# Squares of nine half norms added on the vector engine in float32, with one sum on TensorE

## The chip, the cores and the metric

One Trainium2 chip, eight cores. Each core runs the same program on one of the eight sequences of the batch; there is no traffic between cores. The time is the device time in microseconds of the slowest core. The engines are called PE (TensorE, the matmul engine), ACT (ScalarE), DVE (VectorE), POOL (GpSimd, which here multiplies and issues the weight loads) and SP (SyncE, which issues the other loads and stores).

## The reference

Two layers, each with three sub-layers. Every sub-layer is sandwiched between two RMS norms: one on its input, one on its output before the residual add.

```python
for l in range(DEPTH):                       # DEPTH = 2, x: (8, 2048, 1024) float32
    h = rms_norm(x, g_mix_pre[l])
    ...                                      # conv, RG-LRU and dilated attention on h
    y = jnp.concatenate([y_a, y_b, y_c], axis=-1) @ w_out[l]
    x = x + rms_norm(y, g_mix_post[l])
    h = rms_norm(x, g_mem_pre[l])
    mem_n = rms_norm(mem, g_mem_kv[l])
    y = memory_cross_attn(h, mem_n, w_mem_q[l], w_mem_kv[l], w_mem_o[l])
    x = x + rms_norm(y, g_mem_post[l])
    h = rms_norm(x, g_ffn_pre[l])
    u = causal_dwconv(h @ w_up[l], ffn_conv_w[l], ffn_conv_b[l])
    gt, up = jnp.split(u, 2, axis=-1)
    y = (jax.nn.gelu(gt) * up) @ w_down[l]
    x = x + rms_norm(y, g_ffn_post[l])
```

`rms_norm(y, g)` is `y * rsqrt(mean(y*y) + 1e-6) * g`, with the mean over the 1024 channels.

## The kernel before

Channels lie on the 128 partitions, in eight chunks; tokens lie along the free dimension. The 2048 tokens are worked on in two halves of 1024 (`h` = 0 and 1), and a half is two PSUM banks of 512 columns. A core's PSUM has eight banks, so four such pairs. `open_tile` hands out banks in rotation: a new tile takes the next pair that isn't held, and PE waits until that pair's last tile is emptied.

**Products.** An output product (out projection, cross attention's output, down projection) makes eight tiles per half, one for each chunk of 128 output channels: 16 matmuls of 512 columns for the first two, 44 for the down projection (`pe_proj_out`, `pe_y`, `pe_down`). In `act_y`, ACT reads each finished tile twice: a square in bfloat16 into one of the two buffers of `SQY`, and a copy in float32 that also frees the banks.

**Norms.** A half norm is named (layer, kind, half): mix_post for the out projection, mem_post for the cross attention, ffn_post for the down projection, and mix_pre, mem_pre, ffn_pre for the norms on the inputs. In `pe_stat_y` PE sums the squares over channels: each of the eight squares is multiplied by `MEAN`, a 128x128 matrix of 1/1024, two matmuls of 512 columns, and all 16 add up in one pair of banks that is held from the first to the last. The result is the mean square, already spread over all partitions. `act_root` turns it into the inverse root with a logarithm (which empties the pair) and an exponential. `dve_post` then scales each chunk and adds it to the residual, and the residual's chunks feed the next input norm: ACT squares them into `SQX` (`act_pre`), PE sums them (`pe_stat_x`), ACT takes the root, DVE scales (`dve_pre`).

**Order.** Each engine runs one list of instructions, in order. A `Weave` puts side work into such a list: a side added with a delay takes one step at each tick, a tick comes after each tile of the main work, and `finish` runs what is left at once. `pe_stat_y` is added with delay 1 ahead of its product, so its last pair comes one product after the half's end; for mem_post 1 it is added with delay 3 inside `pe_y` (line 1416) and finished ahead of the up projection, and for ffn_post 1 of layer 0 it is finished at the end of the layer. A square waits until PE has read the buffer's previous square (`sq_used`). ACT's roots are placed in its list behind named tiles: for mem_post 1 and ffn_post 0 behind the first two up tiles, for mem_post 0 behind the first score tile of the other half, for ffn_post 1 behind the last copy.

**Around it.** The up projection makes 44 tiles per half (22 gates and 22 values in turn). ACT copies each tile with one tap of a width-3 convolution, DVE adds the two other taps from PSUM, which frees the banks, ACT applies the gelu, and POOL multiplies gate and value (`pool_product`). `dve_post` and the next input norm are woven into this. Layer 1's projection begins with two tiles each of the RG-LRU's input and gate, then rotary tiles, which DVE rotates (`dve_rope`), and value tiles; DVE's scaling of ffn_post 1 stands ahead of and between the rotary work. Weights come through a ring of four slots (`WS`), each reloaded when a product has used it; the projection's value weights (`WV`) are loaded when the last down product is done.

## Time and profile before

| | |
|---|---|
| time, median of 3 runs | 2238.39 us (2139.4 to 2264.23) |
| time of the profiled execution | 2132.03 us |
| its span on the slowest core (core 7) | 2130.7 us, 34757 instructions |
| spans of the eight cores | 2121.1 to 2130.7 us |
| PE busy | 1961.0 us, 92% |
| DVE busy | 1284.1 us, 60% |
| ACT busy | 1166.5 us, 55% |
| POOL busy | 497.0 us, 23% |
| granted TensorE clock, mean | 0.973 of full speed on core 7 |

The profile is one execution, read on its slowest core; all times in it are counted from that core's first instruction. A line number is that of the kernel's file; where several operations go through one helper, they have its line. A matmul of 512 columns is shown with about 380 ns, but matmuls are pipelined, so its price is the distance between neighbours. Of an engine's idle time the profile names what ended it.

### The profile page before, as it was taken

The numbers are of one execution on the slowest core, as the hardware profiler recorded it, in microseconds if no ns is written. First come the engines' busy times: TensorE is split into PE (matmuls) and PEld (weight loads), VectorE is DVE, ScalarE is ACT, GpSimd is POOL, SyncE is SP. The second block draws the span as 40 slices with busy tenths as digits, with TensorE's granted clock in tenths as the row PEclk, the third lists the DMA queues.
The fourth block names the chain that finished last, engine by engine and source line by source line (L and its number), as shares of the span: only waits on it lengthen the run. The fifth ranks groups of instructions, "written<-read, shape, count | busy, mean of one in ns | idle before, by whom it ended". The sixth has DMA issues, their size and how long they took to land.

```text
span 2130.7 us, 34757 instructions; the slowest of 8 cores (2121.1 to 2130.7 us)
## 1 busy us (share of the span) xinstructions
PE 1961.0 (92%) x12512; PEld 937.7 (44%) x12512; DVE 1284.1 (60%) x1299; ACT 1166.5 (55%) x1581; POOL 497.0 (23%) x514
## 2 busy tenths in 40 slices
PE   5998888999989999999989978799998999999997
PEld 1444554454434444444434445545543444444443
DVE  4377684473569741987056759736443988069823
ACT  1444896765655523666233468867765564155532
POOL 1022121100024521544111212111000544034510
PEclk9999999999999999999999989999999999999999
DMA  9576336651035643566457663456201455435832
GB/s 230 95 141 147 86 83 175 93 85 20 1 50 75 94 76 49 109 112 115 74 94 169 124 139 94 161 103 109 40 1 15 70 90 79 75 58 107 149 74 79
DMA packets 148261, 199.16 MB, mean 93 GB/s; under 512 B 59520, under 2 KB 82304, under 8 KB 148096
## 3 DMA queue, kind: packets, MB, share of 16 engines
q0 software_dynamic: 66016, 114.34, 36.0%
q1 hardware_dynamic: 65184, 78.42, 12.2%
q10 hardware_dynamic: 16896, 4.20, 0.9%
q8 instruction: 105, 1.72, 0.3%
q14 instruction: 60, 0.49, 0.1%
HBM read 272.99 MB, written 20.97 MB: 138 GB/s over the span
## 4 chain that ended last, share of the span: by engine, by line
PE 67%; ACT 10%; DVE 9%; issue 7%; DMA 3%; SPq 2%; POOL 1%; DVEq 0%; ACTq 0%; POOLq 0%
PE psum L382 23%; PE psum L1555 11%; PE psum L371 6%; PE psum L1396 5%; PE psum L1371 5%; PE psum L1585 3%; PE psum L491 2%; PE psum L858 2%; ACT PP L940 2%; SPq L729 2%; PE psum L216 2%; PE psum L228 1%; PE psum L814 1%; DVE XA L344 1%; POOL G L1728 1%
## 5 line engine op out<-in xcount | busy, mean ns | idle before, releaser
L382 PE MATMUL psum<-HA,WS 128*128 128x512 bf16 x1408 | 310.5, 382 | 8.3 <-ACT RS L240 6.0
L382 PE MATMUL psum<-HB,WS 128*128 128x512 bf16 x1408 | 308.3, 379 | 7.7 <-DVE GT L1687 3.8
L1728 POOL TENSOR_TENSOR G<-GT,UU 128x1024 bf16<-128x1024 f32 x88 | 217.4, 2470 | 203.2 <-ACT GT L1662 125.9
L1683 DVE SCALAR_TENSOR_TENSOR GT<-psum,PAR,GT 128x1023 f32<-128x1023 f32 x88 | 112.5, 1278 | 234.6 <-ACT GT L1652 234.2
L423 ACT ACTIVATE SQY<-psum 128x1024 bf16<-128x1024 f32 x88 | 90.2, 1025 | 291.0 <-PE psum L1555 188.0
L1555 PE MATMUL psum<-G,WD 128*128 128x512 bf16 x1056 | 231.3, 379 | 0.0
L382 PEld LDWEIGHTS psum<-HA,WS 128*128 128x128 bf16 x1408 | 137.7, 98 | 177.0 <-issue 15.2
L382 PEld LDWEIGHTS psum<-HB,WS 128*128 128x128 bf16 x1408 | 136.0, 98 | 176.9 <-issue 15.3
L400 POOL DMA_DIRECT2D WS<-w_up x176 | 98.4, 560 | 455.6 <-PE psum L382 352.0
L1555 PEld LDWEIGHTS psum<-G,WD 128*128 128x128 bf16 x1056 | 103.4, 98 | 124.5
L371 PE MATMUL psum<-HA,WS 128*128 128x512 bf16 x512 | 125.5, 402 | 14.1 <-DMA WS<-w_in 4.4
L1683 DVE SCALAR_TENSOR_TENSOR UU<-psum,PAR,UU 128x1023 f32<-128x1023 f32 x88 | 112.5, 1279 | 35.9 <-ACT UU L1652 35.3
L940 ACT ACTIVATE PP<-psum 128x1024 bf16<-128x1024 f32 (+2 forms) x128 | 120.6, 955 | 19.0 <-PE psum L814 18.9
L1396 PE MATMUL psum<-PM,BM 128*128 128x512 bf16 x512 | 119.1, 387 | 8.2 <-ACT DN L1477 6.9
L1687 DVE SCALAR_TENSOR_TENSOR GT<-psum,PAR,GT 128x1022 f32<-128x1022 f32 x88 | 112.7, 1281 | 9.9 <-DVE GT L1683 0.9
L1687 DVE SCALAR_TENSOR_TENSOR UU<-psum,PAR,UU 128x1022 f32<-128x1022 f32 x88 | 112.7, 1281 | 9.2
L653 DVE TENSOR_TENSOR RT<-psum,CSN 128x512 f32<-128x512 f32 x128 | 80.2, 683 | 61.0 <-PE psum L371 61.0
L371 PE MATMUL psum<-HB,WS 128*128 128x512 bf16 x512 | 113.4, 381 | 0.0
L1159 DVE TENSOR_TENSOR PP<-PP,MSK 128x1024 bf16<-128x1024 bf16 (+2 forms) x128 | 86.7, 684 | 41.2 <-ACT PP L940 40.3
L814 PE MATMUL psum<-QT,KT 64*128 64x128 bf16 (+1 forms) x1072 | 73.9, 252 | 38.8 <-ACT PP L940 24.1
L1652 ACT ACTIVATE UU<-psum,PAR 128x1024 f32<-128x1024 f32 (+1 forms) x88 | 106.5, 1211 | 0.0
L1652 ACT ACTIVATE GT<-psum,PAR 128x1024 f32<-128x1024 f32 (+1 forms) x88 | 106.3, 1208 | 0.0
(203 smaller groups left out, 3196.5 us busy)
## 6 DMA issues: line engine op xcount, KB each, us to landing
WS<-w_up POOLq DMA_DIRECT2D x176, 256.0 KB, 4.1
WD<-w_dn POOLq DMA_DIRECT2D x48, 352.0 KB, 4.6
WS<-w_in POOLq DMA_DIRECT2D x64, 256.0 KB, 5.3
VR<-vd SPq DMA_DIRECT2D x24, 512.0 KB, 5.0
XB<-xT SPq DMA_DIRECT2D x16, 512.0 KB, 12.2
WS<-w_out POOLq DMA_DIRECT2D x32, 256.0 KB, 4.6
WK<-w_mkv POOLq DMA_DIRECT2D x16, 512.0 KB, 10.3
X<-UPB SPq DMA_DIRECT2D x192, 33.8 KB, 2.2
```

Of the source, the lines that this page charges most:

```text
L371: mm = pe.matmul(ps[b], WS[:, s, kc, :], rhs(kc), start=kc == 0, stop=kc == 7)
L382: mm = pe.matmul(ps[b + tq], WS[:, s, kc, :], rhs(kc, tq), start=kc == 0, stop=kc == 7)
L400: pool.dma_start(out=WS[:, n % 4, :, :], in_=w_source(w)).then_inc(*bk.hit("ws%d" % (n % 4), ("w", w), by=16))
L814: mm = pe.matmul(out, KT[rows(hh), p, keys], tokens(QT[rows(hh), p, :], queries), start=True, stop=True)
L940: act.activation(out=dst[:, :, 0:wd], in_=pair(bk.bank(tile)).rearrange("p (a t) -> p a t", a=2)[:, :, 0:wd], func=AF.Exp, scale=0.125).th ...
L1371: mm = pe.matmul(ps[b + tq], AM[:, dc, at:at + 128], HH[h][:, dc, tbs(tq)], start=dc == 0, stop=dc == 7)
L1396: mm = pe.matmul(ps[b + tq], BM[:, kc, 128 * oc:128 * oc + 128], PM[:, kc, tbs(tq)], start=kc == 0, stop=kc == 7)
L1555: mm = pe.matmul(ps[b + tq], WD[:, n % 3, i, :], G[:, gc, tbs(tq)], start=gc == 0, stop=gc == NGC - 1)
L1652: act.activation(out=out[:, 2 * h:HT], in_=psum[:, b * TB + 2 * h:b * TB + HT], func=AF.Identity, bias=par(l, "ffn_conv_b", cc), scale=par ...
L1683: dve.scalar_tensor_tensor(out=out[:, 1:HT], in0=psum[:, b * TB:b * TB + HT - 1], scalar=par(l, "ffn_conv_w", 3 * cc + 1), in1=out[:, 1:HT ...
L1687: dve.scalar_tensor_tensor(out=out[:, 2:HT], in0=psum[:, b * TB:b * TB + HT - 2], scalar=par(l, "ffn_conv_w", 3 * cc), in1=out[:, 2:HT], o ...
L1728: pool.tensor_tensor(out=G[:, gc, :], in0=conv_buf(gc, 0), in1=conv_buf(gc, 1), op=ALU.mult).then_inc(*bk.hit("g", ("g", l, h, gc)))
```

## The change

For nine half norms the squares are no longer summed over the eight chunks by PE. The nine are mix_post 0, mem_post 0, mem_post 1 and ffn_post 0 of both layers (the table `SUMMED`) and ffn_post 1 of layer 0.

- ACT still squares each tile into the two buffers of `SQY`, now waiting for the add two chunks earlier instead of PE. The first two squares of a half also wait until the buffers and the accumulator are free of older use (`square_free`).
- DVE makes seven adds per half (`add_squares`): the first adds squares 0 and 1 into a float32 accumulator, the next five add one square each, and the seventh writes the sum as bfloat16 into `SQY`'s second buffer. The accumulator lies over `SQX` for ffn_post and over half of `DN` (the cross attention's denominators) for the others. The adds stand in DVE's list ahead of the scaling of the same half; for mix_post 0 ahead of the memory norm as well.
- PE makes one pair of matmuls with `MEAN` on that sum (`pe_sum`), and opens the pair of banks only then. The pair stands behind the first tile of the following work: the first product of the other half (mix_post 0), the first score tile (mem_post 0), the first up tile (mem_post 1, ffn_post 0), and for ffn_post 1 behind the first two tiles of layer 1's projection.
- `DN` shares its place with the convolution buffers and the later denominators, so two ACT instructions get a wait for the last add: the fifth denominator, and the first two up tiles of half 0.

The two mix_post 1 halves and the very last norm stay as they were.

```diff
+    SUM = SQX.rearrange("p a t -> p (a t)").bitcast(F32)
+    SUMMED = {("ffn_post", 0): (SUM, ("ffn_pre", 1)), ("mix_post", 0): (DN[:, 0, :], None),
+              ("mem_post", 0): (DN[:, 0, :], ("mix_post", 1)), ("mem_post", 1): (DN[:, 0, :], ("mem_post", 0))}
+
+    def summed(nm):
+        return nm[1:] in SUMMED or nm == (0, "ffn_post", 1)
+
+    def square_free(nm, c):
+
+        if c >= 2:
+            return [("added", nm, max(c - 2, 1))]
+        l, kind, h = nm
+        if kind == "mix_post":
+            return [("cat", l, 1, 3), ("lru_out", l, 3), ("attn", l, 3, 3)]
+        return [("full", ("norm", (l + 1, "mix_pre", 0) if (kind, h) == ("ffn_post", 1) else (l, *SUMMED[(kind, h)][1])))]
+
+    def add_squares(dve, nm, c):
+
+        acc = SUM if nm[1:] == ("ffn_post", 1) else SUMMED[nm[1:]][0]
+        new = SQY[:, c % 2, :]
+        for w in bk.due("dve", ("sq", nm, c), *([("sq", nm, 0), *square_free(nm, 0)] if c == 1 else [("added", nm, c - 1)])):
+            dve.wait_ge(*w)
+        dve.tensor_tensor(out=new if c == 7 else acc, in0=SQY[:, 0, :] if c == 1 else acc, in1=new, op=ALU.add).then_inc(
+            *bk.hit("added", ("added", nm, c)))
+
+    def pe_sum(pe, nm):
+
+        tile = ("norm", nm)
+        b, emptied = bk.open_tile(tile, 2)
+        for w in bk.due("pe", ("added", nm, 7), *emptied):
+            pe.wait_ge(*w)
+        for tq in range(2):
+            mm = pe.matmul(ps[b + tq], MEAN, SQY[:, 1, tbs(tq)], start=True, stop=True)
+        mm.then_inc(*bk.hit("full", ("full", tile)))
...
-        slot, prev = bk.take("sqy", 2, (nm, oc))
-        for w in bk.due("act", ("full", tile), *[("sq_used", *key) for key in prev]):
...
+        if summed(nm):
+            sq, free = SQY[:, oc % 2, :], square_free(nm, oc)
+        else:
+            slot, prev = bk.take("sqy", 2, (nm, oc))
+            sq, free = SQY[:, slot, :], [("sq_used", *key) for key in prev]
+        for w in bk.due("act", ("full", tile), *free):
...
-                pe_tiles(pe, l, h, (("b_x", g, 4 + g), ("b_gate", g, 6 + g)))
+                pe_tiles(pe, l, h, (("b_x", g, 4 + g),))
+                if h == 0 and i == 0:
+                    pe_sum(pe, (l - 1, "ffn_post", 1))
+                pe_tiles(pe, l, h, (("b_gate", g, 6 + g),))
...
-        weave.add(pe_stat_y(pe, (l, "mem_post", 1)), 3)
...
-                weave.add(pe_stat_y(pe, (l, "mix_post", 0)), 1)
...
                 weave.finish(kv)
+                weave.add(pe_sum_side(pe, (l, "mix_post", 0)))
...
-                weave.add(pe_stat_y(pe, (l, "mem_post", 0)), 1)
                 pe_y(pe, weave, l, 0)
+                weave.add(pe_sum_side(pe, (l, "mem_post", 0)))
...
                 weave.finish()
+                weave.add(pe_sum_side(pe, (l, "mem_post", 1)))
                 weave.add(pe_stat_x(pe, (l, "ffn_pre", 1)), 6, 3)
                 pe_up(pe, weave, l, 0)
                 weave.finish()
-                weave.add(pe_stat_y(pe, (l, "ffn_post", 0)), 1)
                 pe_down(pe, weave, l, 0)
+                weave.add(pe_sum_side(pe, (l, "ffn_post", 0)))
...
-                    weave.add(pe_stat_y(pe, (l, "ffn_post", 1)), 1)
                     pe_down(pe, weave, l, 1)
-                    weave.finish()
...
                 dve_mix(dve, l)
+                for c in range(1, 8):
+                    add_squares(dve, (l, "mix_post", 0), c)
                 dve_kv_norm(dve, l)
...
+                for c in range(1, 8):
+                    add_squares(dve, (l, "mem_post", 1), c)
                 weave.add(dve_post(dve, (l, "mem_post", 1), yt), 3, 3)
```

The adds of the other halves are put into DVE's list in the same way: mem_post 0 behind the scaling of mem_pre 1, ffn_post 0 behind that of ffn_pre 1, ffn_post 1 of layer 0 behind that of layer 1's mix_pre 0.

## Rows read from the trace of the kernel before

**Rows 1.** The page, the chain that ended last, share of the span by engine
```profile
PE 67%; ACT 10%; DVE 9%; issue 7%; DMA 3%; SPq 2%; POOL 1%; DVEq 0%; ACTq 0%; POOLq 0%
```

**Rows 2.** Windows, cross attention: us; busy PE, PEld, DVE, ACT, POOL; PEclk; DMA
```profile
488.00:521.00 33.00, 32.54 (x151) 14.78 (x152) 1.75 (x2) 15.63 (x17) 0.00 (x0) 1.00 0.05 9
```

**Rows 3.** Chain in order of time, down product of layer 0: start, us, what
```profile
784.64 9.50 PE psum L1555 x44
794.57 9.50 PE psum L1555 x44
```

**Rows 4.** Groups by line, the output norms' statistic: busy, mean ns, idle before
```profile
L216 PE MATMUL psum<-SQY,MEAN 128*128 128x512 bf16 x176 | 52.2, 380 | 5.2 <-ACT SQY L423 5.0
```

**Rows 5.** Lines L1248 and L344, DVE: duration in ns, least, median, most
```profile
L1248 DVE TENSOR_TENSOR BG<-T1a,BG x4: 1212/1213/1216, 170.8 to 1240.5; 128x1024 bf16<-128x1024 f32 x4
L344 DVE TENSOR_TENSOR XA<-XA,HA x24: 1212/1218/3381, 392.3 to 1941.9; 128x1024 f32<-128x1024 f32 x24
```

**Rows 6.** Timeline of DVE, its first work behind two halves: start, us, [idle before]
```profile
597.37 1.28 DVE L1683 SCALAR_TENSOR_TENSOR GT<-psum,PAR,GT 128x1023 f32<-128x1023 f32 x1 [25.93 <-ACT GT L1652]
...
1082.21 2.48 DVE L334 SCALAR_TENSOR_TENSOR HB<-HB,PAR,RS 128x1024 f32<-128x1024 f32 x2 [68.12 <-ACT RS L244]
```

**Rows 7.** Timeline, end of mem_post 0 in layer 0: PE, then ACT
```profile
517.16 0.59 PE L216 MATMUL psum<-SQY,MEAN 128*128 128x512 bf16 x2
517.42 1.02 ACT L423 ACTIVATE SQY<-psum 128x1024 bf16<-128x1024 f32 x1 [1.96 <-PE psum L1396]
```

**Rows 8.** Timeline of PE, from mem_post 1 into the up projection, layer 0
```profile
588.17 1.03 PE L216 MATMUL psum<-SQY,MEAN 128*128 128x512 bf16 x4
590.03 0.59 PE L216 MATMUL psum<-SQY,MEAN 128*128 128x512 bf16 x2 [0.83 <-ACT SQY L423]
591.86 0.59 PE L216 MATMUL psum<-SQY,MEAN 128*128 128x512 bf16 x2 [1.24 <-ACT SQY L423]
592.29 7.07 PE L382 MATMUL psum<-HA,WS 128*128 128x512 bf16 x32
601.87 18.92 PE L382 MATMUL psum<-HA,WS 128*128 128x512 bf16 x80 [2.51 <-ACT RS L240]
...
623.39 10.52 PE L382 MATMUL psum<-HA,WS 128*128 128x512 bf16 x48 [1.32 <-DVE GT L1687]
```

**Rows 9.** Windows, two stretches behind waits of PE, columns as above
```profile
601.90:607.00 5.10, 5.10 (x17) 2.02 (x18) 1.49 (x2) 0.97 (x1) 0.00 (x0) 0.70 0.27 48
1081.10:1084.60 3.50, 3.46 (x9) 1.36 (x10) 2.39 (x2) 1.33 (x3) 1.05 (x2) 0.50 1.70 166
```

**Rows 10.** Timeline, from ffn_post 1 into layer 1's projection: PE, then DVE
```profile
1076.28 0.59 PE L216 MATMUL psum<-SQY,MEAN 128*128 128x512 bf16 x2
1077.71 0.59 PE L216 MATMUL psum<-SQY,MEAN 128*128 128x512 bf16 x2 [0.83 <-ACT SQY L423]
1081.14 16.46 PE L371 MATMUL psum<-HA,WS 128*128 128x512 bf16 x64 [2.84 <-ACT RS L240]
...
1112.98 3.08 PE L491 MATMUL psum<-WV,HA 128*128 128x512 bf16 x8 [2.42 <-DVE RT L653]
1092.60 0.69 DVE L653 TENSOR_TENSOR RT<-psum,CSN 128x512 f32<-128x512 f32 x1 [4.44 <-PE psum L371]
```

**Rows 11.** DMA issues in 1060:1135: size, median us to landing
```profile
WS<-w_in POOLq DMA_DIRECT2D x8, 256.0 KB, 5.3
...
WV<-w_in POOLq DMA_DIRECT2D x1, 1024.0 KB, 11.1
```

**Rows 12.** Timeline of PE, up projection's second half in layer 0
```profile
845.98 17.43 PE L382 MATMUL psum<-HB,WS 128*128 128x512 bf16 x80 [0.91 <-ACT RS L240]
865.49 0.78 PE L228 MATMUL psum<-SQX,MEAN 128*128 128x512 bf16 x2 [2.08 <-ACT SQX L259]
```

**Rows 13.** Timeline, fourth up tile in layer 0: DVE, then POOL
```profile
616.94 3.37 DVE L344 TENSOR_TENSOR XB<-XB,HB 128x1024 f32<-128x1024 f32 x1
616.45 2.77 POOL L1728 TENSOR_TENSOR G<-GT,UU 128x1024 bf16<-128x1024 f32 x1 [1.49 <-ACT GT L1662]
```

## What the change will do, forecast before it was run

> **What bounds the kernel now.** I read the chain that ended last first: 67% of it lies on TensorE (PE) [rows 1]. So a matmul taken out can shorten the run, but only where PE is the engine that ends last, and I looked at that stage by stage. In the cross attention's first output half PE is busy 32.54 of 33.00 us, while DVE has 1.75 us of work and POOL none [rows 2]. In the down product the chain is 44 matmuls in 9.50 us and then a gap of 0.43 us to the next 44, which is one pair of statistic matmuls [rows 3]. So a matmul of 512 columns costs 0.216 us, a product of 16 costs 3.45 us, and a statistic pair is paid in full, 0.43 us.
>
> All statistic matmuls of output norms are one group of 176, eleven half norms of 16 [rows 4]. The diff's table names four kinds of half norm, each in both layers, and ffn_post 1 of layer 0 comes on top: nine half norms at run time. The two mix_post 1 halves keep their 16.
>
> **Part 1, matmuls out of steady products.** A half norm goes from 16 statistic matmuls to 2, so 14 x 0.216 = 3.02 us. For mix_post 0, mem_post 0 and ffn_post 0 the last statistic pair already stands one product behind the half's end, and the new pair stands at that same place. Six halves: 18.1 us.
>
> What hides the adds is DVE's idle time. It gets seven adds of 128x1024 per half, 63 in all. An add of one float32 and one bfloat16 operand into the accumulator is not in the trace; the nearest rows are a two-input operation of that width with bfloat16 out, 1.21 us, and the residual add in float32, 1.22 us at the median and 3.38 at most [rows 5]. I take 1.22, since most of those adds lie there; the ends are 1.21 and 3.38. DVE stands idle ahead of the first scaling of every half in question, 25.9 us at the least and 68.1 at the most [rows 6], and products come every 3.45 us or slower, so at 1.22 us the adds cost nothing. Without that cover they would cost 63 x 1.22 = 77 us. What is queued behind a waiting add on DVE is the scaling of the same half, which needs the root anyway, and for mix_post 0 the small memory norm, whose reader on PE comes a whole half later.
>
> Only the last add is exposed. In mem_post 0 the last product has left PE at 517.16 and its square starts at 517.42 for 1.02 us [rows 7]. Square until 518.4, some 0.2 of handover, an add of 1.22, another 0.2: the sum is ready near 520.1. PE, with no pair to do at 517.16, ends the next product at 520.6. So 0.5 us to spare, cost nothing; an add of 3.38 would make a wait of 3.38 - 1.22 - 0.5 = 1.7 us.
>
> POOL's and SP's loads keep their places in the order, each tied to the same product as before, so they come earlier with PE.
>
> **Part 2, mem_post 1, both layers.** Four statistic pairs stand between products: 1.7 us. The rest stands behind the last product and ahead of the up projection: from 588.17 to 592.29 there are four pairs and two waits for a square, 0.83 and 1.24 us [rows 8]. Squares lag there because each needs the buffer that PE reads two chunks earlier, and PE reads late. With the change the up projection follows the last product at once, 4.1 us earlier, and one pair (0.4 us) stands between its first two tiles.
>
> Next comes a wait of 2.51 us at the third up tile, ended by the root's logarithm [rows 8]: the statistic holds a pair of PSUM banks through the half, and this pair is next in the rotation. The changed kernel opens that pair between the first two up tiles. Of four pairs its turn comes back at the fifth up tile, two products later, so this wait goes. With it goes the slow stretch behind it: in 601.90 to 607.00 the granted clock is 0.70, a mean of stretches at 1.2 and at 2.4 GHz, after PE had stood idle for 2.5 us [rows 9], and 80 matmuls take 18.92 us [rows 8] where 80 x 0.216 is 17.25: 1.7 us. What is late next is the eighth up tile, at 623.39 after a wait of 1.32 us for DVE [rows 8]. From the last product to there it is 35.2 us; 4.1, 2.5 and 1.7 come off and 0.4 is added, so 27.3. Followed tile by tile at today's durations, the residual add's long 3.37 us included [rows 13], DVE frees the banks for the eighth tile at about the same time, 27.2, so the wait in front of it stays as it is. That is 7.9 us, with the 1.7 between products 9.6 per layer: 19.2 us. The ends are 3.0 per layer (all gaps only move to DVE) and 11 (the last wait goes too).
>
> **Part 3, ffn_post 1 of layer 0.** Six pairs between products give 2.6 us. Then, from the end of the last product at 1076.28, PE has two pairs, waits 0.83 us for the square and 2.84 us for the root, and starts layer 1's projection at 1081.14 [rows 10]. Its first 64 matmuls take 16.46 us instead of 13.8 [rows 10]: the granted clock is 0.50, the level of 1.2 GHz, in 1081.10 to 1084.60, after those waits [rows 9]. If all of this went, 4.9 + 2.7 - 0.4 = 7.2 us more, 9.8 in all: the upper end. But the sum now comes behind two projection tiles, so it ends 3.9 us after the last product. From the old sum's end (1077.71 and 0.43) to DVE's first scaling (1082.21 [rows 6]) it is 4.1 us, and DVE then scales for 5.9 us before its rotary work (1092.60 less 4.44 of idle [rows 10], less 1082.21). So rotary work starts 3.9 + 4.1 + 5.9 = 13.9 us after the last product, 16.3 now. That is 2.4 us, and since PE's next long wait (2.42 us) is for this very work [rows 10], the stretch goes by DVE. From below weights bound it: the value weights land 11.1 us after an issue tied to the last product, and the next input weights queue behind them, 5.3 us each [rows 11], so that the first rotary group would end only some 1.8 us earlier than now (an estimate from these two). I take 2.4 + 2.6 = 5.0 us; the ends are 4.4 and 9.8.
>
> **Part 4, the up projection behind ffn_post 0.** There too the bank wait goes, 0.91 us, but a little later the next norm's statistic waits 2.08 us for a square that hangs on DVE's residual add [rows 12]. That chain starts where it did, so this wait only grows to 3.0. Counted at nothing; the ends are 0 and 0.9 us in each layer.
>
> **The sum.** 18.1 + 19.2 + 5.0 = 42.3 us. The profiled execution took 2132.0 us, 1.3 us of it outside the slowest core's span; 2132.0 - 42.3 = 2089.7, so 2090. The three runs shown have a median of 2238.4 and a lowest of 2139.4. The profile lies 0.3% under the lowest and 4.8% under the median, so the forecast is for an execution like the profiled one.
>
> **Rivals.** (a) The gaps come back. Parts 2 and 3 let PE run ahead of a root that DVE still waits for. If DVE then sets the pace of the first up and rotary tiles, only the matmuls count, 9 x 3.02 = 27.2 us: 2105. For it speaks that both stretches already wait for DVE [rows 8, 10]; against it that these waits are 1 to 2 us long and far from taking in 8.
>
> (b) Adds contested by POOL. The residual add at 616.94 takes 3.37 us where a product of POOL has started at 616.45 [rows 13]. At that price the last add costs 1.7 us in each of nine halves: 2090 + 15 = 2105. POOL has nothing to do in the cross attention's first output half [rows 2], which speaks against it. The Trainium skill (SBUF — State Buffer, section Who interferes with whom) says that a DVE instruction with two SBUF inputs contends with a GpSimd instruction that reads SBUF, and that whichever issues first holds the shared port for its whole length. By that rule, which speaks against this change, every add could be hit; the row at 616.94 agrees with it.
>
> (c) Slower: the adds become the pace. A square needs the buffer of the add two chunks before, and the copy that frees the banks stands behind the square on ACT. So above 3.45 us per add PE is held at each of the 42 adds that go with 3.45 us products (mix_post 0, mem_post 0 and 1). It costs 42 x (add - 3.45): at 4.5 us per add the gain is gone, at 5.5 us the time is 2090 + 86 = 2176. The dearest row is 3.38 [rows 5].
>
> (d) More: part 3 at its upper end, and the last waits of parts 2 and 4 gone: 42.3 + 4.8 + 2.6 + 1.8 = 51.5, so 2080 or 2081.
>
> (e) No effect, since waits for the adds eat what the matmuls give: 2132.
>
> **Chances.** Forecast 0.54 (2084 to 2097), (a) 0.25, (b) 0.06, (c) 0.03, (d) 0.09, (e) 0.03. The range reaches from (d) to just past (a) and (b), 2079 to 2108; left out are (c), (e) and tails. About 2% is what a measurement of this kernel can tell from no change, here 2089.4, just under the forecast, whose 0.54 is therefore split evenly. Faster: 0.27 and (d), 0.36. Within 2%: 0.27, (a), (b) and (e), 0.61. Slower: 0.03.
>
> **What would show it.** Right: the group of 176 down to 32 beside 18 matmuls of sums, 44 matmuls on 44 with no gap in the down product, the first up tile directly behind the last product of mem_post 1, no wait for the root's logarithm at the third, granted clock 1.00 there, adds of 1.2 us. Wrong: PE waits for an add ahead of a sum, adds above 2 us, longer waits for DVE in the first ten up tiles or in layer 1's first rotary tiles.

## The result, and the profile after

The changed kernel took 2117.43 us (median of four) beside 2139.4 and 2142.2 us of the kernel before on the same chip: a ratio of **0.9882, 95% interval 0.9863 to 0.9900**. By the ratio that is 25 us less, where the forecast was 42 (2090, range 2079 to 2108). One execution of it, at 2290 us, and some of the runs below were disturbed and are left out of the ratios, stages and comparisons.

The change does what it says. Groups of the changed kernel's slowest core (line, engine, operation, count | busy us, mean ns | idle before):

```profile
L370 DVE TENSOR_TENSOR DN<-DN,SQY 128x1024 f32<-128x1024 f32 x30 | 36.8, 1225 | 59.8 <-ACT SQY L466 59.8
...
L370 DVE TENSOR_TENSOR SQX<-SQX,SQY 128x1024 f32<-128x1024 f32 x15 | 18.4, 1225 | 124.2 <-ACT SQY L466 124.2
...
L216 PE MATMUL psum<-SQY,MEAN 128*128 128x512 bf16 x32 | 9.5, 379 | 0.2
...
L380 PE MATMUL psum<-SQY,MEAN 128*128 128x512 bf16 x18 | 5.4, 379 | 0.0
```

The 176 statistic matmuls of [rows 4] are 32, with 18 of the sums; an add takes 1.225 us, as [rows 5] had it, and DVE waits for squares ahead of the adds, never PE for an add: the 18 sums had no idle time in front, on any of the eight cores. In mem_post 0 the last add ends at 521.58 and the sum starts at 522.30, 0.7 us to spare (0.5 in the forecast). Timeline (start, duration, idle before and what ended it):

```profile
520.35 1.23 DVE L370 TENSOR_TENSOR SQY<-DN,SQY 128x1024 bf16<-128x1024 f32 x1 [2.23 <-ACT SQY L466]
```
```profile
522.30 0.59 PE L380 MATMUL psum<-SQY,MEAN 128*128 128x512 bf16 x2
```

Behind mem_post 1 the up projection now starts at once. The wait of 2.51 us at the third tile [rows 8] is gone, and the granted clock of the first tiles is 1.00 (0.70 in [rows 9]); what is late next is the statistic and the eighth tile, as before. The eighth tile starts 27.2 us after the last product (614.89 less 587.70), as forecast; before it was 35.2:

```profile
587.70 3.62 PE L421 MATMUL psum<-HA,WS 128*128 128x512 bf16 x16
591.15 0.59 PE L380 MATMUL psum<-SQY,MEAN 128*128 128x512 bf16 x2
591.58 20.88 PE L421 MATMUL psum<-HA,WS 128*128 128x512 bf16 x96
613.14 0.79 PE L228 MATMUL psum<-SQX,MEAN 128*128 128x512 bf16 x2 [0.68 <-ACT SQX L259]
614.89 10.52 PE L421 MATMUL psum<-HA,WS 128*128 128x512 bf16 x48 [0.96 <-DVE GT L1733]
```
```profile
592.00:612.00 20.00, 20.00 (x94) 9.09 (x93) 15.77 (x11) 12.40 (x16) 8.36 (x8) 1.00 0.49 67
```

(the second fence: window, length, busy us of PE, PE's weight loads, DVE, ACT and POOL, granted clock, DMA share, GB/s).

Where the rest went shows in a table of stages. A stage runs from its first matmul to the next stage's first matmul; each number is the median of the eight cores, from two profiles of each kernel (the second pair from the control runs below). The forecast's share stands beside the change of the means.

```
stage                                        before           after          forecast   came
layer 0: projection and mixing               323.2, 327.4     327.0, 324.2      0       +0.3
  output projection (mix_post 0)              82.2,  82.1      81.7,  81.8     -3.0     -0.4
  second part of the cross attention and
  first up projection (mem_post 0, 1)        268.9, 269.3     256.3, 256.1    -12.6    -12.9
  first down product, second up (ffn_post 0) 242.9, 244.8     241.9, 242.1     -3.0     -1.9
  second down product, layer 1's projection
  and mixing (ffn_post 1)                    393.2, 392.9     394.6, 390.9     -5.0     -0.3
layer 1: output projection (mix_post 0)       82.2,  82.1      83.7,  83.7     -3.0     +1.6
  as in layer 0 (mem_post 0, 1)              268.0, 268.5     256.4, 256.1    -12.6    -12.0
  as in layer 0 (ffn_post 0)                 240.9, 241.4     239.0, 239.1     -3.0     -2.1
rest                                         196.8, 196.9     197.2, 197.8      0       +0.7
sum                                                                           -42.2    -27.0
```

The cross attention gave what was forecast; three other places did not.

**Output projection.** The products are 16 on 16, yet the first product of the second half waits (core 6, layer 0):

```profile
386.43 0.38 PE L1357 MATMUL psum<-SQX,MEAN 128*128 128x256 bf16 x2
389.30 0.59 PE L421 MATMUL psum<-CA,WS 128*128 128x512 bf16 x2 [2.49 <-ACT RS L240]
```
```profile
386.75 1.02 ACT L466 ACTIVATE SQY<-psum 128x1024 bf16<-128x1024 f32 x1 [1.12 <-PE psum L1357]
387.67 1.01 ACT L469 COPY YFX<-psum 128x1024 f32<-128x1024 f32 x1
388.56 0.49 ACT L240 ACTIVATE RS<-psum,CST 128x256 f32<-128x256 f32 x1
```

What ends the wait is the logarithm of the *memory* norm's mean (the ACTIVATE of 128x256 at 388.56), which in ACT's list stands behind the half's last square and copy. By the code's rotation over four pairs of banks, counted from the first product's pair 0, that mean sits in one bank of pair 1, opened behind the fifth product; the sixth to the eighth take pairs 2, 3 and 0, and pair 1 is due again. Before, the statistic of mix_post 0 held a pair of its own through the half, and the rotation fell otherwise. In layer 1 the same wait is 2.76 us and is followed by a stretch at the lower clock:

```profile
1421.28 0.59 PE L421 MATMUL psum<-CA,WS 128*128 128x512 bf16 x2 [2.76 <-ACT RS L240]
```
```profile
1421.30:1426.50 5.20, 5.20 (x17) 2.06 (x18) 3.25 (x8) 0.24 (x1) 0.00 (x0) 0.67 0.39 70
```

A granted clock of 0.67 is a mean of stretches at 1.2 and at 2.4 GHz; the 16 matmuls of that product take 5.1 us instead of 3.5.

**Layer 1's projection.** PE starts it right behind the last down product and stands for the third rotary weight, whose load POOL issues behind the value, identity and gate weights:

```profile
1070.86 3.62 PE L410 MATMUL psum<-HA,WS 128*128 128x512 bf16 x16
1074.32 0.59 PE L380 MATMUL psum<-SQY,MEAN 128*128 128x512 bf16 x2
1074.75 7.07 PE L410 MATMUL psum<-HA,WS 128*128 128x512 bf16 x32
1087.59 5.29 PE L410 MATMUL psum<-HA,WS 128*128 128x512 bf16 x16 [5.77 <-DMA WS<-w_in]
1092.71 3.62 PE L537 MATMUL psum<-WV,HA 128*128 128x512 bf16 x16
```
```profile
1071.59 2.49 POOL L720 DMA_DIRECT2D WV<-w_in  x1 [13.74 <-PE psum L1601]
1073.28 1.34 POOL L722 DMA_DIRECT2D EYE<-ident  x1
1073.81 2.92 POOL L724 DMA_DIRECT2D GW<-gw  x4
1075.88 1.37 POOL L439 DMA_DIRECT2D WS<-w_in  x1
```

That wait is long, but it is not what the stage loses. DVE's rotary work starts 13.8 us after the last product on all eight cores (13.9 in the forecast), and PE comes to wait for that work further on, ahead of the projection's 105th matmul with weights from `WS` (those of the values and statistics not counted). There the gain is larger than forecast, and it melts behind that point. The table counts from the last down product's first matmul; each number is a mean over the medians of four profiles without this half norm's change (two of the kernel before, two of runs below) and of five with it:

```
                                             without    with    gain
105th matmul of layer 1's projection          122.7     116.9    5.8
first matmul of its second half               164.7     159.9    4.8
end of the projection                         243.3     240.1    3.2
end of the mixing (stage medians added)       394.0     392.2    1.8
```

One thing that happens there is a stretch at the lower clock behind the wait for the rotary work, where that wait is long (core 0, whose weight wait was 2.92 us; core 6 had 5.77 there and 1.64 here, and no such stretch):

```profile
1097.32 7.85 PE L410 MATMUL psum<-HA,WS 128*128 128x512 bf16 x28 [3.38 <-DVE RT L699]
```
```profile
1097.30:1101.30 4.00, 3.98 (x11) 1.46 (x12) 1.67 (x3) 0.35 (x1) 0.00 (x0) 0.58 0.43 159
```

In ten profiles with this half norm changed (the run with stretched adds left out), 80 cores, the second half starts 41.8 to 42.3 us behind that matmul in all 46 places where the wait was at most 2.1 us, and 43.6 to 45.0 us behind it in 21 of the 24 where it was 3.3 to 3.4 us. Another is a wait of 1.86 to 2.02 us at the border to the mixing:

```profile
1235.78 0.67 PE L860 MATMUL psum<-QT,KT 64*128 64x128 bf16 x8 [1.86 <-DVE UPB L643]
```

It stands on all eight cores wherever the banks come round as in the changed kernel (four profiles) and nowhere else; the score tiles have fixed banks in the code. In the other kernels with changed half norms the mixing is some 2 us longer without it, so it seems to move time and not to cost it; that is not shown. The rest of what melts is open.

**Second up projection.** The wait of 0.91 us for the root [rows 12] is gone, the statistic's of 2.08 is now 3.41, as the forecast's 3.0, but a stretch at a granted clock of 0.67 follows, and the 64 matmuls behind it take 15.32 us where they took 14.03 before:

```profile
831.06 24.34 PE L421 MATMUL psum<-HB,WS 128*128 128x512 bf16 x112
858.80 0.99 PE L228 MATMUL psum<-SQX,MEAN 128*128 128x512 bf16 x2 [3.41 <-ACT SQX L259]
859.60 15.32 PE L421 MATMUL psum<-HB,WS 128*128 128x512 bf16 x64
```
```profile
858.80:864.00 5.20, 5.20 (x17) 1.97 (x18) 4.99 (x5) 1.84 (x4) 2.90 (x2) 0.67 0.42 124
```

In layer 1 the same stage has waits of 0.8 us for DVE at every fourth tile, in both kernels (core 0 of the changed one; 14.79 us from one to the next, where 64 matmuls take 13.8):

```profile
1887.65 13.97 PE L421 MATMUL psum<-HB,WS 128*128 128x512 bf16 x64 [0.82 <-DVE GT L1733]
1902.43 13.97 PE L421 MATMUL psum<-HB,WS 128*128 128x512 bf16 x64 [0.81 <-DVE GT L1733]
```
```profile
1895.14 1.27 DVE L334 SCALAR_TENSOR_TENSOR HA<-HA,PAR,RS 128x1024 f32<-128x1024 f32 x1
1896.34 3.37 DVE L344 TENSOR_TENSOR XA<-XA,HA 128x1024 f32<-128x1024 f32 x1
```
```profile
1895.51 3.11 POOL L1774 TENSOR_TENSOR G<-GT,UU 128x1024 bf16<-128x1024 f32 x1 [1.85 <-ACT GT L1708]
```

### The profile page after: what moved, and what is told of

It is laid out like the page before. It is cut to its first block, busy times and chain, and to the rows that moved or that the text cites. A ratio compares the mean times of both kernels' runs of the same rounds, so it can differ in the third digit from the quotient of the medians.

```text
span 2116.7 us, 34680 instructions; the slowest of 8 cores (2102.0 to 2116.7 us)
## 1 busy us (share of the span) xinstructions
PE 1933.2 (91%) x12386; PEld 927.9 (44%) x12386; DVE 1362.8 (64%) x1362; ACT 1165.2 (55%) x1581; POOL 495.9 (23%) x514
## 4 chain that ended last, share of the span: by engine, by line
PE 63%; ACT 10%; DVE 8%; issue 7%; SPq 6%; DMA 4%; POOL 1%; DVEq 0%; ACTq 0%; POOLq 0%
PE psum L421 24%; PE psum L1601 11%; PE psum L1442 5%; PE psum L1417 5%; PE psum L410 4%; PE psum L1631 3%; SPq L1324 3%; SPq L775 3%; PE psum L904 2%; ACT PP L986 2%; PE psum L860 2%; PE psum L228 1%; DMA WS<-w_up 1%; DVE XA L344 1%; DMA WS<-w_in 1%
```

## The experiments

All stage numbers are again medians of eight cores. "Changed kernel" is the one the case is about; the ratios are to the kernel before on the same chip.

**Controls.** Both kernels again, as they are.

> The changed kernel once more, unaltered, as the yardstick for the three beside it and for what a stage varies by. Theory (the change itself costs the lost time): the stages that came out longer than before in the first profile stay so, layer 0's projection and mixing 327 us instead of 323, layer 1's mixing 151.6 instead of 149.3 (medians of the cores). Rival (these two stages, whose code is the same, only vary from one execution to the next): they come out somewhere between 320 and 330, and 148 and 154. The ratio to the kernel before is 0.988 in both.

> The kernel before once more, for a second profile of it. Theory: layer 0's projection, whose code the change leaves as it is, varies from one execution to the next, so it comes out anywhere from 170 to 176 us, and layer 1's mixing anywhere from 148 to 154. Rival: 160.5 and 149.3 us for layer 1's projection and mixing, as in the first profile, are what this kernel does, and the longer ones of the changed kernel (163.6 and 151.3 in its second profile) belong to the change.

Layer 0's projection took 172.4 and 175.0 us in the kernel before, 175.5 and 172.4 in the changed one; layer 1's 160.5 and 159.2 against 167.0 and 163.6. The first only varies, as the rival had it; the second is longer with the change, in part because it now starts 4.9 us earlier behind the last product. Layer 1's mixing (149.3 and 150.3; 151.6 and 151.3) fits both expectations. Two executions of the changed kernel took 2105.3 and 2108.8 us; they are too few for an interval.

**One pair of banks skipped.**

```
                 weave.finish(kv)
+                bk.next_bank = (bk.next_bank + 2) % 8
                 weave.add(pe_sum_side(pe, (l, "mix_post", 0)))
```

> One pair of PSUM banks is skipped in the rotation ahead of the output projection's second half; nothing else differs from the changed kernel. Theory A: the first product of that half waits 2.49 us because it gets the pair whose one bank the memory norm's mean still holds until its logarithm, which stands behind the last copy on ACT. Then the wait goes, the stretch at the lower clock behind it too, and the output projection goes from 81.7 (layer 0) and 83.7 us (layer 1) to about 79.2 in both: 7 us less in all, ratio 0.985. Rival B: the half is paced by ACT and DVE around the root, and the wait only moves to the next tile: both stages stay within 0.5 us, ratio 0.988.

Ratio 0.9847 (0.9832 to 0.9863); the output projection took 79.2 us in both layers, 3.0 less than before the change. Core 6, layer 1: 16 on 16 across the border of the halves, granted clock 1.00.

```profile
1409.89 0.38 PE L1357 MATMUL psum<-SQX,MEAN 128*128 128x256 bf16 x2
1410.11 0.59 PE L421 MATMUL psum<-CA,WS 128*128 128x512 bf16 x2
```
```profile
1410.10:1415.30 5.20, 5.20 (x27) 2.36 (x26) 3.05 (x6) 3.71 (x5) 1.08 (x2) 1.00 0.89 153
```

Theory A holds to the tenth of a microsecond in the stages: the bank alone kept the output projection's share, 7 us in both layers. The run times show less clearly how much of it arrives: the two ratios differ by 7 us, but this run's median, 2103.5 us, lies only 3.6 under the mean of the control's two executions on its own chip.

**ffn_post 1 undone.** (`summed` without `(0, "ffn_post", 1)`, its statistic back in the down product, its sum and adds out.)

> The last down product of layer 0 has its statistic matmuls back, as in the kernel before; the other eight half norms stay changed. That product then takes 83.4 us instead of 76.0. Theory A: layer 1's projection goes by its weight loads, which are queued behind the value weights and tied to the last product, so it gets about 6.5 us shorter again (167 to 160.5), and the change of this half norm is worth 1 us at most: ratio 0.988 to 0.989. Rival B: the longer projection in the changed kernel came from something else, and this half norm is worth the 5.0 us of the forecast: ratio 0.9905.

Ratio 0.9904 (0.9891 to 0.9918). Layer 1's projection fell to 158.8 us and the down product rose to 83.4, 242.2 together, as before the change (243.9 and 242.6) and against 243.0, 239.6, 239.5, 239.5 and 238.7 in five profiles with this half norm changed: worth about 3 us. To the end of layer 1's mixing the mean of the four profiles without it is 394.0 us and of those five 392.2: 1.8 us. By the stages it is nearer to theory A, by the ratio, whose interval touches that of the changed kernel, to rival B; and on its own chip its 2115.4 us beside 2105.3 and 2108.8 is nearer to rival B too. In the stages it is not the 5.0 of the forecast, and the run times do not settle it.

**Next norm's statistic one tile later.** (`pe_stat_x` of layer 1's first norm at 8 instead of 7, its squares at 7 instead of 6.)

> In layer 0's second up projection, the next norm's statistic and its squares begin one tile later (behind the eighth tile, not the seventh). Theory A: the wait of 3.45 us for its first square and the 1.5 us at the lower clock behind it both go, since the residual add is done by then: that stage goes from 165.9 to about 161, or to 162.5 where the wait for DVE in the tiles behind it takes over, and the run is 3 to 5 us shorter: ratio 0.986. Rival B: DVE is late by as much in the tile after, the wait moves there: 165 to 166, ratio 0.988.

Ratio 0.9875 (0.9857 to 0.9893), stage 164.8 us. The lower clock behind the statistic is gone, but PE now waits for DVE at the ninth, tenth and twelfth tiles, 1.62 + 1.01 + 2.57 us, and on two of eight cores a slow stretch follows the last of these (32 matmuls in 8.75 us, else 7.07): mostly rival B. DVE, not the statistic, is late there.

**Rotary weights first**, on top of the skipped pair.

```
                 pool.wait_ge(*w)
+            pool_feed(pool, wts.index[("in", l, 0, 4)] + 5)
         pool.dma_start(out=WV.rearrange(...), ...)
```

> The kernel with the skipped bank pair, and in it the load of the third and fourth rotary weights of layer 1 issued by POOL ahead of the value weights, the identity and the gate weights, not behind them. Theory A: after the changed last down product PE stands 5.8 us for the third rotary weight, whose issue is queued behind 5 us of other issues and whose bytes are queued behind the value weights; issued first, it is there in time, and layer 1's projection goes from 163.5 to 160 or 161: ratio 0.983 to 0.9835. Rival B: the value weights come later by as much as PE gains and the value products wait instead, or DVE's rotary work sets the pace: the stage stays within 1 us, ratio 0.9847.

Ratio 0.9837 (0.9820 to 0.9855), beside 0.9847 on another chip: not to be told apart. The stage got 2.5 us shorter, as theory A has it (161.0, and 160.1 to 161.6 in three more kernels below with this edit), although the wait moved as rival B says (core 0):

```profile
1074.40 1.89 PE L410 MATMUL psum<-HA,WS 128*128 128x512 bf16 x8 [0.58 <-DMA WS<-w_in]
1081.99 5.46 PE L537 MATMUL psum<-WV,HA 128*128 128x512 bf16 x16 [5.71 <-DMA WV<-w_in]
1102.01 12.25 PE L410 MATMUL psum<-HA,WS 128*128 128x512 bf16 x55 [0.74 <-DVE RT L699]
```
```profile
1102.00:1106.00 4.00, 3.94 (x18) 1.86 (x20) 1.66 (x3) 0.87 (x2) 0.53 (x1) 1.00 0.55 156
```

The 105th matmul still starts 116.9 us after the last down product's first, so the weight wait had cost nothing up to there. But the wait in front of that matmul is now 2.4 us or less on all 32 cores of the four profiles, the granted clock behind it stays at 1.00, and the second half starts 41.8 to 42.3 us later on every core. By these rows most of the 2.5 us are the slow stretch's, which neither theory had.

**Only the gate weights behind.** The same feed placed between the value weights and the identity.

> The kernel with the skipped bank pair; the third and fourth rotary weights of layer 1 stand behind the value weights on POOL but ahead of the identity and the gate weights. Theory A (bytes): the value weights' transfer of 11 us is what the third rotary weight waits for, so it lands when it did, some 16.5 us after the last down product, and the wait ahead of it stays 5 to 6 us. Rival B (issues): POOL's 2.9 us of issuing the gate weights kept it back, so it lands 1.5 us earlier and the wait is 4.3 us. The ratio is 0.984 to 0.985 in both; it is the wait that tells.

The wait ahead of the third rotary weight was 1.98 us at the median of the cores, beside 2.77 with the pair skipped alone (the 5.8 of the expectation was the slowest core's). That is 0.8 us less, between the two theories, from ranges that overlap (1.7 to 3.8 us, 2.6 to 5.1); that the rest is transfer is not shown. The 105th matmul starts at 116.9 us here too. Ratio 0.9826 (0.9799 to 0.9852).

**An add made to stand for four.**

```
+        for i in range(3 if c > 1 else 0):
+            dve.tensor_tensor(out=acc, in0=acc, in1=acc, op=ALU.max)...   # and a wait for it
         dve.tensor_tensor(out=new if c == 7 else acc, ..., op=ALU.add)
```

> The changed kernel with each add from the third square on led by three operations of the same size that leave the sum as it is (float32, in place), so an add stands for four, some 5.2 us. Theory A: an add is hidden as long as it is shorter than a product, 3.45 us in the output projection and the cross attention and 4.75 in the down products. At 5.2 us the last sum of a half comes 6 x (5.2 - 3.45) + 4 - 2 = some 12 us late in each of the six halves of 3.45 us products, and some 5 us in the three halves of down products: 85 us in all, ratio 1.03, the cross attention's stage from 97.2 to about 122, the down product and its first up tile 5 us longer. Rival B: only the last add of a half is exposed, 3.3 us in each of nine halves: 30 us in all, ratio 1.002.

Ratio 1.0321 (1.0302 to 1.0341). The cross attention's output stage (97.2 to 112.0 and 113.1 us) and the first up projection behind it (159 to 178.1 and 176.8) carry most of it, the output projection 9.5 and 7.5 us; the second up projection, behind the down product, got 4.3 and 4.5 us. In mem_post 0 the sum waits 13.1 us, 12 expected:

```profile
538.96 3.88 DVE L371 TENSOR_TENSOR DN<-DN 128x1024 f32<-128x1024 f32 x3
542.94 1.23 DVE L374 TENSOR_TENSOR SQY<-DN,SQY 128x1024 bf16<-128x1024 f32 x1
```
```profile
544.47 1.01 PE L384 MATMUL psum<-SQY,MEAN 128*128 128x512 bf16 x2 [13.09 <-DVE SQY L374]
```

Theory A, so the slower rival's mechanism is real at 5.2 us an add. Where it sets in was not measured; at 1.2 us no sum waits.

**The old bank for the sum of mem_post 1.** (The third up tile is opened at that sum's banks.)

> The changed kernel, but the third up tile of both layers is put into the very PSUM banks that the sum of the cross attention's second half went to, as they came round in the kernel before. Theory A: the change in that half gains most by this: the third tile then waits some 2.5 us for the root's logarithm again, and 1.7 us go at the lower clock behind it: the first up projection goes from 159 to 162 or 163 us in both layers, 6 to 8 us in all, ratio 0.9915. Rival B: DVE sets the pace at the eighth up tile, so a wait at the third is taken out of the waits that follow: 159 to 160 us, ratio 0.988 to 0.989.

Ratio 0.9899 (0.9883 to 0.9916), between the two theories; the first up projection took 161.5 and 161.6 us, 2.6 more. Core 4:

```profile
594.51 3.62 PE L422 MATMUL psum<-HA,WS 128*128 128x512 bf16 x16
600.64 17.43 PE L422 MATMUL psum<-HA,WS 128*128 128x512 bf16 x80 [2.51 <-ACT RS L240]
```
```profile
600.70:606.00 5.30, 5.30 (x25) 2.38 (x26) 1.74 (x3) 2.58 (x4) 0.53 (x1) 1.00 0.18 33
```

The wait is the old one to the hundredth and is paid in full. A slow stretch behind it (80 matmuls in 19.1 us, not 17.43) shows in 2 of the 16 places only (eight cores, two layers). Theory A for the bank, not for the clock.

**DVE's scaling one tile earlier**, in the kernel with both edits above.

```
-                weave.add(dve_post(dve, (l, "ffn_post", 0), yf), 3, 4)
+                weave.add(dve_post(dve, (l, "ffn_post", 0), yf), 2, 4)
```

> The kernel with the skipped bank pair and the rotary weights first, and in both layers DVE begins the scaling and residual add behind the first down half one up tile earlier (behind the second tile, not the third). Theory A: in the first ten tiles of the second up projection DVE is late because it scales only at 836.94 though the root is there at 828.73, and stands idle 2.8 and 1.3 us before that; with the scaling in that idle time the wait of 3.45 us for the next norm's first square and the 1.5 us at the lower clock go: layer 0's stage from 165.7 to 161 or 162, layer 1's from 162.6 to about 161: ratio 0.981. Rival B: DVE now holds the third tile's convolution back by 4 us, and PE waits for banks there instead: both stages within 1 us of 165.7 and 162.6, ratio 0.9837.

Ratio 0.9801 (0.9786 to 0.9817). The gain was not where either theory had it: layer 0's stage went to 165.1 only (rival B there), layer 1's from 162.6 to 153.3. Core 0: 37 tiles without a wait (the trace lacks a few of their matmuls), and around a residual add of the same stage:

```profile
1856.41 127.93 PE L421 MATMUL psum<-HB,WS 128*128 128x512 bf16 x580 [0.74 <-DVE UU L1734]
```
```profile
1902.54 1.91 DVE L334 SCALAR_TENSOR_TENSOR YFX<-YFX,PAR,RS 128x1024 f32<-128x1024 f32 x1
1904.38 1.21 DVE L344 TENSOR_TENSOR XA<-XA,YFX 128x1024 f32<-128x1024 f32 x1
```
```profile
1901.01 2.36 POOL L1775 TENSOR_TENSOR G<-GT,UU 128x1024 bf16<-128x1024 f32 x1 [1.92 <-ACT GT L1709]
```

Every four tiles DVE has four pairs of convolution steps (8 x 1.29), one scaling and one add: 10.3 + 1.2 + 3.3 = 14.8 us while the add runs beside POOL's product, which is the spacing of PE's waits; 10.3 + 1.9 + 1.2 = 13.4 once it runs behind it, under PE's 13.8.

**The same step in the kernel before.**

> The kernel before, with nothing changed but DVE's scaling behind the first down half, which begins one tile earlier. Theory A: layer 1's second up projection goes by DVE, whose residual adds run beside POOL's products, in the kernel before as in the changed one; so the step by one tile gives the same here, 161.9 or 162.4 to about 153 us, layer 0's stage 0 to 2 us, ratio 0.9945 to 0.996, and what the change lost in that stage, 1 us, was DVE's pace. Rival B: it is the earlier start of PE in the changed kernel that moved the products and adds onto each other: 160 to 162 us here, ratio 0.999 to 1.

Ratio 0.9965 (0.9935 to 0.9995); layer 1's stage 153.4 us, layer 0's 165.6. By the stage this is theory A; the ratio lies just above its span. With DVE's pace gone, the down product and the up projection behind it took 79.0 + 153.4 = 232.4 us here and 76.0 + 153.3 = 229.3 in the changed kernel: the product's 3.0 us arrive in full.

**Edits together.**

> The kernel with the skipped bank pair, the rotary weights first and the next norm's statistic one up tile later in layer 0's second up projection. Theory: the three edits add up as they did alone, 7 us for the banks, 1 to 2.5 for the weights, 1.3 for the statistic: ratio 0.9825. Rival: what the two small ones gave is within what the stages vary by: ratio 0.984 to 0.985, as with the banks alone.

Ratio 0.9831 (0.9815 to 0.9847), as the theory had it, though its interval does not exclude the rival's lower end.

> The kernel with the skipped bank pair, the rotary weights first, DVE's scaling behind the first down half one tile earlier, and the next norm's statistic in layer 0's second up projection one tile later. Theory A: a residual add that does not run beside a product on POOL takes 1.2 us, not 3.4, so DVE has slack there; with the statistic one tile later its squares are ready too, and layer 0's stage goes from 165.1 to 157 to 160 us, near the 156 that 44 products and nine statistic pairs take: ratio 0.977 to 0.978. Rival B: the statistic's squares on ACT set that stage, whatever tile they go with: 163 to 165 us, ratio 0.980.

Ratio **0.9750 (0.9710 to 0.9790)**, 2084.9 us at the median: the fastest version, ahead of both kernels, and a lower ratio than either theory had. Layer 0's second up projection took 161.4 us (158.9 to 165.0 by core), less than rival B's 163 and more than theory A's 160; 0.92 and 1.02 us of waits for DVE remain in its first tiles (core 0).

## Why the prediction was wrong, point by point

- **Part 1, mix_post 0: failed.** The step "the new pair stands at that same place" looked at the order of the matmuls and not at the banks. With the held pair gone the rotation brings the second half's first product onto the bank of the memory norm, which ACT empties behind its last copy. 6.0 us were forecast, +1.2 came; one skipped pair gives 5.9 (82.15 to 79.2 in both layers). The same reasoning about a pair coming round again was made for the up projection, two stages later, and not here.
- **Part 1, mem_post 0, and part 2, mem_post 1: right in their sum.** 25.2 us forecast, 24.9 came. The bank wait, sized at 2.51, costs 2.6 when it is put back. The term of 1.7 us for the slow clock was read from one core [rows 8, 9] and is mis-sized: over both profiles of the kernel before, 80 matmuls behind that wait took 17.4 us in most places and 18.9 to 19.1 in 9 of 32, and the first up projection was little shorter without the slow stretch (161.5 to 162.9 us in layer 0 of the first profile) than with it (162.8 to 163.0). The sum held because of the other calculation, DVE's banks for the eighth tile at 27.2 us: it starts at 27.0 to 27.2 us after the last product on six of eight cores in either layer, and some 0.6 later on two cores whose traces lack a few matmuls.
- **Part 1, ffn_post 0, and part 4: failed by 2 us.** The products gave 3.0 each. In layer 0 the wait grew as said, to 3.4, but a slow stretch of 1.3 us came with it, which the forecast had looked for only where waits go, not where one grows. In layer 1 the stage goes by DVE, whose waits at every fourth tile stand in the trace of before and were not read.
- **Part 3, ffn_post 1: right as far as it was followed, and mis-sized for the stage.** The rotary work starts at 13.8 us (13.9 forecast), and 5.8 us are gained by the projection's 105th matmul, where 5.0 was forecast. The step that failed is to take that gain for the stage's, with nothing counted behind it: 3.2 us are left at the end of the projection and 1.8 at the end of the mixing. The lower end of 4.4 had the wrong cause, since the weights behind the value weights set no time up to the 105th matmul: PE waits 3 to 6 us for them and less for DVE later. A slow stretch behind DVE's wait takes part of the gain, some 2 us on a core that has it; the rest is open.
- **The adds: right.** 1.21 to 1.23 us each on every core, none beside a compute instruction of POOL, hidden ahead of all 18 sums, with 0.7 us to spare in mem_post 0. (Of the two idle times that the forecast took from [rows 6], the 25.9 us stand ahead of a convolution step and not of a scaling; the cover was there.)
- **The base.** The forecast counts from the profiled execution, 2132.0 us, and the two executions beside the changed kernel took 2139.4 and 2142.2. Of the 28 us between 2089.7 and 2117.4, some 9 are that and 19 the saving.
- **Rivals.** (a) priced 27.2 us, and the stages came to 27.0, but that is luck: its mechanism, DVE pacing the first up and rotary tiles, did not do it: DVE does pace them, but the forecast had counted on that, and their gains came. Of the 15 us that the stages lack, 7.2 were a bank in the output projection, and the rest lay in smaller places. (b) did not touch the adds. The Trainium skill (SBUF — State Buffer, section Who interferes with whom) says that a DVE instruction with two SBUF inputs contends with a GpSimd instruction that reads SBUF, and that issue order decides who blocks; the trace agrees, on the residual add, 3.37 us beside a product and 1.21 behind it. (c)'s mechanism was tried and holds at 5.2 us an add, but its price of 42 x (add - 3.45), 74 us there, is short of the 91 that came: the halves with down products pay as well.

## What to carry to other kernels

When a statistic that held PSUM banks is taken out, follow the rotation of the banks through the whole stage, tile by tile, also past small tiles of other work: what the missing matmuls give is lost if the next product gets a bank that ACT empties last. Follow a gain to the end of its stage, too, and not only to the first wait that it shortens. And before counting a shorter PE stage as shorter time, look for waits that come at a fixed spacing in the stage behind it: at 14.8 us for 13.8 us of matmuls another engine sets the pace, and one residual add moved by one tile was worth as much there (9 us) as three half norms.

## What the runs showed of the chip beyond that

- A wait of a given length does not fix what the clock does behind it. Behind 2.48 us in layer 0's output projection six of eight cores of the first profile took 81.7 us for the stage and two 83.5; behind the same bank's wait in layer 1, 2.76 to 2.86 us, seven of eight took 83.5 to 83.8; behind 3.4 us in the second up projection 64 matmuls took 15.0 to 16.4 us, not 14.0, on all eight cores. Behind the wait for the rotary work, 3.3 to 3.7 us were followed by the slow stretch in 5 of 14 places of the kernels without the change of ffn_post 1 and, at 3.3 to 3.4 us, in 21 of 24 with it.
- Two engines that work beside each other can both pay. In the rows at 1895 us DVE's scaling runs from 1895.14 to 1896.41, POOL's product from 1895.51 to 1898.62 (3.11 us) and DVE's add from 1896.34 to 1899.71 (3.37). Apart, the product takes 2.36 and the add 1.21: each looks as if it stood still until the other engine's earlier instruction had ended. In the kernel with DVE's step moved, the scaling at 1902.54 takes 1.91 us and ends 1.08 after the product; the add behind it takes 1.21.
